# Half-k handover of the activations, a reordered first group, and a final pass in turns of four

**Profiler page.** The page is one execution under the profiler, slowest core; times in us unless marked ns, Lnnn a source line. Parts: engine busy times, 40 slices in busy tenths (PEclk is TensorE's granted clock), DMA queues, the critical chain, the costliest instruction groups (busy, mean ns, idle before and its releaser), DMA issues. The chain is left out here.

```text
span 2349.7 us, 48647 instructions
## 1 busy us (share of the span) xinstructions
PE 2147.8 (91%) x13933; PEld 1866.1 (79%) x13934; DVE 1487.2 (63%) x2691; ACT 1298.7 (55%) x2476; POOL 763.4 (32%) x750
## 2 busy tenths in 40 slices
PE   5999999999999993999999992999998999999991
PEld 5999999999999992888888881787877777777781
DVE  6666555566656664667777766676666675766662
ACT  4556556665556564455555541565556665655552
POOL 2000000000000001233334433566665666665664
PEclk9999999999999996999999995999999999999996
DMA  7111111111111114544444434777799899879873
GB/s 175 37 36 36 36 36 36 51 47 36 45 36 36 36 36 128 175 143 150 145 144 148 148 132 140 185 211 212 191 268 279 215 261 253 216 210 273 258 173 101
DMA packets 265379, 321.38 MB, mean 137 GB/s; under 512 B 86705, under 2 KB 213681, under 8 KB 265330
## 3 DMA queue, kind: packets, MB, share of 16 engines
q1 hardware_dynamic: 209874, 219.84, 28.8%
q0 software_dynamic: 55472, 101.17, 17.8%
HBM read 262.76 MB, written 147.21 MB: 174 GB/s over the span
## 5 line engine op out<-in xcount | busy, mean ns | idle before, releaser
L110 PE MATMUL proj<-u_hi,w_lo 128*128 128x256 f32 x1792 | 524.4, 293 | 28.6 <-DVE u_lo L550 12.3
L111 PE MATMUL proj<-u_lo,w_hi 128*128 128x256 f32 x1792 | 508.6, 284 | 0.0
L112 PE MATMUL proj<-u_hi,w_hi 128*128 128x256 f32 x1792 | 508.4, 284 | 0.0
L110 PEld LDWEIGHTS proj<-u_hi,w_lo 128*128 128x128 f32 x1792 | 344.8, 192 | 46.3 <-issue 39.3
L111 PEld LDWEIGHTS proj<-u_lo,w_hi 128*128 128x128 f32 x1792 | 345.1, 193 | 1.2
L112 PEld LDWEIGHTS proj<-u_hi,w_hi 128*128 128x128 f32 x1792 | 345.0, 193 | 0.0
L879 POOL MEMSET unused<- 128x660 int32 x1 | 0.6, 647 | 901.2 <-POOLq L118 901.2
L110 PE MATMUL gu<-gu_hi,x_lo 128*128 (+1 forms) x680 | 276.5, 407 | 6.3 <-DVE gu_lo L1715 6.3
L111 PE MATMUL gu<-gu_lo,x_hi 128*128 (+1 forms) x680 | 270.3, 398 | 0.0
L112 PE MATMUL gu<-gu_hi,x_hi 128*128 (+1 forms) x680 | 269.6, 396 | 0.0
L1497 POOL DMA_INDIRECT h_rows<-ys,slots x87 | 168.8, 1940 | 56.4 <-issue 25.8
(11 more groups left out here) (334 smaller groups left out, 5038.0 us busy)
## 6 DMA issues: line engine op xcount, KB each, us to landing
gu_raw<-in_w_gate SPq DMA_DIRECT2D x32, 1024.0 KB, 7.5
gu_raw<-in_w_up SPq DMA_DIRECT2D x32, 1024.0 KB, 11.3
dn_raw<-in_w_down SPq DMA_DIRECT2D x32, 1024.0 KB, 13.7
xt<-in_x SPq DMA_DIRECT2D x34, 512.0 KB, 4.7
mt<-mixT SPq DMA_DIRECT2D x34, 512.0 KB, 4.4
x_tile<-in_x SPq DMA_DIRECT2D x34, 512.0 KB, 5.1
h_rows<-h_tile SPq DMA_DIRECT2D x32, 512.0 KB, 4.2
u_rows<-u_tile SPq DMA_DIRECT2D x32, 512.0 KB, 2.7
```

Source lines behind the costliest of these rows:

```text
L110: pe.matmul(out, w_lo, x_hi, start=first, stop=False)
L111: pe.matmul(out, w_hi, x_lo, start=False, stop=False)
L112: return pe.matmul(out, w_hi, x_hi, start=False, stop=last)
```

**Timings so far.**

| quantity | value |
|---|---|
| median of 3 runs | 2355.37 us |
| the profiled execution's own time | 2351.43 us |
| its span | 2349.7 us |
| PE busy | 2147.8 us (91%) |
| DVE busy | 1487.2 us (63%) |
| ACT busy | 1298.7 us (55%) |
| POOL busy | 763.4 us (32%) |
| mean granted TensorE clock | 0.967 |

**Task.**

```python
def reference(x, norm1_g, w_in, ...):
    h = x
    u = rms_norm(h, norm1_g)
    proj = u @ w_in                                   # 1024 -> 1792: x_rnn, y_gate, q, k, v
    xr, yr, q, k, v = jnp.split(proj, SPLITS, axis=-1)
    xc = causal_depthwise_conv(xr, conv_w, conv_b)
    rnn = rg_lru(xc, w_rg, b_rg, w_ig, b_ig, lru_lambda) * gelu(yr)
    att = sliding_window_attention(q, k, v, attn_sinks)   # window 128, ALiBi, sinks
    mix = concat([rms_norm(rnn, rnn_out_g), rms_norm(att, attn_out_g)])
    h = h + mix @ w_out
    u2 = rms_norm(h, norm2_g)
    h = h + hierarchical_moe(u2, ...)   # 4 groups x 8 experts: best group, then best 2 experts in it
    return rms_norm(h, final_g)
```

**Patch.**

`u_transposed`, `u_hi_done` and `u_lo_done` count halves of k instead of whole tiles, in every group, and the first projection waits half by half. In group 0 the constants are asked for after six weight chunks are split, the next tokens after chunk 11 has been asked for, ScalarE releases the banks before its weight splits and takes squares and lambda after the splits, and VectorE does all weight splits ahead of the lambda chain and two of the slopes. A bin ending at expert 27 is added. The tail has turns of four with the indices of the first turn loaded before the expert loop and those of the next at each turn. The fill of the lists has three parts instead of four.

```diff
--- before.py
+++ after.py
@@ -54,7 +54,7 @@
 TJ = TOK // P
...
 LIST = T + P
-BINS_END = (7, 15, 23, 28, 29, 30, 31)
+BINS_END = (7, 15, 23, 27, 28, 29, 30, 31)
 BINS = len(BINS_END)
...
 KEYS = TOP + 1
@@ -192,6 +192,8 @@
             return sum(len(pieces_of(c)) for c in range(m % NSTAGE, m + 1, NSTAGE))
...
 
+        UH = 2
+        KH = KD // UH
         consts_in = sig("consts_in", 0)
...
         tables_ready, lambda_abs, lambda_exp = sig("tables_ready", 0), sig("lambda_abs", 0), sig("lambda_exp", 0)
@@ -200,8 +202,8 @@
         w_hi_done, w_lo_done = sig("w_hi_done", 0), sig("w_lo_done", 0)
...
         x_squared, rms_done, x_scaled = sig("x_squared", TJ, TJ), sig("rms_done", 1, 1), sig("x_scaled", TJ, TJ)
-        u_transposed = sig("u_transposed", TJ, TJ)
-        u_hi_done, u_lo_done = sig("u_hi_done", TJ, TJ), sig("u_lo_done", TJ, TJ)
+        u_transposed = sig("u_transposed", UH * TJ, UH * TJ)
+        u_hi_done, u_lo_done = sig("u_hi_done", UH * TJ, UH * TJ), sig("u_lo_done", UH * TJ, UH * TJ)
         v_transposed, v_taken = sig("v_transposed", 1), sig("v_taken", 1)
...
         projected, proj_taken = sig("projected", NCH), sig("proj_taken", NCH, 2)
@@ -232,15 +234,12 @@
             for j in range(TJ):
...
             sp.dma_start(g1[:], norm1_g[0].partition_broadcast(P)).then_inc(g1_in.sem, 16)
-            for m in range(NCH):
-                w_lo_done.wait(sp, 0, m - NSTAGE + 1)
-                stage_w(m)
             sp.sem_inc(a_stored.sem, 16)
...
                 for j in range(TJ):
-                    u_transposed.wait(sp, g, j + 1 - TJ)
+                    u_transposed.wait(sp, g, UH * (j + 1 - TJ))
                     x_in[j].by(sp.dma_start(xt[:, j], x_tiles[nxt * TJ + j]))
...
             def store_a(g):
@@ -253,7 +252,11 @@
                 sp.sem_inc(begun, 1)
...
 
-            load_x(1, 0)
+            for m in range(NCH):
+                w_lo_done.wait(sp, 0, m - NSTAGE + 1)
+                stage_w(m)
+                if m == NSTAGE + 5:
+                    load_x(1, 0)
             store_b(0)
...
                 load_x(sp.snap((g + 1) % NG), g)
@@ -278,6 +281,7 @@
             for t in (xr, kT, vT, carry):
...
             pool.memset(wg[:], 0.0).then_inc(const_ready.sem, 1)
+            w_hi_done.wait(pool, 0, NSTAGE)
             for dst, src in ((lam, lru_lambda), (cb, conv_b), (brg, b_rg), (big, b_ig)):
...
                             allow_slow_non_contiguous=True).then_inc(consts_in.sem, 16)
@@ -297,13 +301,16 @@
                 x_scaled.wait(pe, g, j + 1)
...
                     ins = pe.transpose((tp, sc)[j][:, k], xt[:, j, k * P:(k + 1) * P], ident[:])
-                u_transposed.by(ins)
+                    if k % KH == KH - 1:
+                        u_transposed.by(ins)
 
...
                 for k in range(KD):
+                    if m == 0 and k % KH == 0:
+                        u_lo_done.wait(pe, g, (k // KH + 1 - UH) * TJ)
                     ins = product3(pe, bank[m % 2][:, 0:TOK], w_cols(w_hi, k, m), w_cols(w_lo, k, m),
...
                 projected.by(ins)
@@ -353,13 +360,10 @@
             pe.sem_inc(pv_done.sem, 1)
...
             def group(g):
-                u_lo_done.wait(pe, g, 0)
                 for m in range(2 + G):
...
                 proj_taken.wait(pe, g, 2 + G)
-                if isinstance(g, int):
-                    pe.wait_ge(consts_in.sem, 16 * NCONST)
                 project(g, 6)
...
                 project(g, 7)
@@ -370,6 +374,8 @@
                 project(g, 10)
...
                 transpose_p(g, 0)
+                if isinstance(g, int):
+                    pe.wait_ge(consts_in.sem, 16 * NCONST)
                 gate(g, 0)
...
                 attend(g, 0)
@@ -400,9 +406,10 @@
                 x_squared.wait(a, g, TJ)
...
 
-            def take_hi(g, j):
-                u_transposed.wait(a, g, j + 1)
-                u_hi_done.by(a.activation(u_hi[:, :, j * P:(j + 1) * P], (tp, sc)[j][:], ACT.Copy))
+            def take_hi(g, j, half):
+                u_transposed.wait(a, g, UH * j + half + 1)
+                ks = slice(KH * half, KH * half + KH)
+                u_hi_done.by(a.activation(u_hi[:, ks, j * P:(j + 1) * P], (tp, sc)[j][:, ks], ACT.Copy))
 
...
                 w_staged[m % NSTAGE].wait(a, 0, staged_by(m))
@@ -412,13 +419,14 @@
             for j in range(TJ):
...
             rms(-1)
-            for j in range(TJ):
-                take_hi(-1, j)
-            for m in range(5):
-                split_hi(m)
+            for half in range(UH):
+                for j in range(TJ):
+                    take_hi(-1, j, half)
             a.sem_inc(proj_taken.sem, 2)
...
             a.sem_inc(ot_taken.sem, 1)
+            for m in range(6):
+                split_hi(m)
             def take(g, m, dst, scale=1.0):
...
                 proj_taken.by(a.activation(dst, bank[m % 2][:, 0:TOK], ACT.Copy, scale=scale))
@@ -468,9 +476,6 @@
                 first = isinstance(g, int)
...
                 if first:
-                    a.wait_ge(lambda_abs.sem, 1)
-                    a.activation(lb[:], la[:], ACT.Exp, scale=-1.0).then_inc(lambda_exp.sem, 1)
-                    split_hi(5)
                     split_hi(6)
...
                     gelu_tanh(g - 1)
@@ -481,16 +486,27 @@
                 else:
...
                 take(g, 2, qT[:, 0], scale=HD ** -0.5)
-                for j in range(TJ):
-                    if first:
-                        split_hi(9 + 2 * j)
-                        split_hi(10 + 2 * j)
-                    square_x(g, j)
-                    take(g, 3 + j, qT[:, 1 + j], scale=HD ** -0.5)
-                rms(g)
+                if first:
+                    take(g, 3, qT[:, 1], scale=HD ** -0.5)
+                    split_hi(9)
+                    split_hi(10)
+                    take(g, 4, qT[:, 2], scale=HD ** -0.5)
+                    split_hi(11)
+                    split_hi(12)
+                else:
+                    for j in range(TJ):
+                        square_x(g, j)
+                        take(g, 3 + j, qT[:, 1 + j], scale=HD ** -0.5)
+                if not first:
+                    rms(g)
+                take(g, 5, qT[:, 3], scale=HD ** -0.5)
                 if first:
                     split_hi(13)
-                take(g, 5, qT[:, 3], scale=HD ** -0.5)
+                    for j in range(TJ):
+                        square_x(g, j)
+                    rms(g)
+                    a.wait_ge(lambda_abs.sem, 1)
+                    a.activation(lb[:], la[:], ACT.Exp, scale=-1.0).then_inc(lambda_exp.sem, 1)
                 v_transposed.wait(a, g, 1)
...
                 xr_free.wait(a, g, 0)
@@ -517,8 +533,9 @@
                 a.activation(kT[:, 0:CHUNK], kT[:, TOK:], ACT.Copy)
...
                 take(g, 13, yg[:, 3])
-                for j in range(TJ):
-                    take_hi(g, j)
+                for half in range(UH):
+                    for j in range(TJ):
+                        take_hi(g, j, half)
                 proj_taken.wait(a, g, NCH)
...
                 take_gates(g, 3)
@@ -545,10 +562,11 @@
                     x_scaled.by(v.scalar_tensor_tensor(out=xt[:, j], in0=xt[:, j], scalar=rstd[:, j:j + 1], in1=g1[:],
...
 
-            def take_lo(g, j):
-                u_hi_done.wait(v, g, j + 1)
-                u_lo_done.by(v.tensor_tensor(u_lo[:, :, j * P:(j + 1) * P], (tp, sc)[j][:],
-                                             u_hi[:, :, j * P:(j + 1) * P].bitcast(F32), ALU.subtract))
+            def take_lo(g, j, half):
+                u_hi_done.wait(v, g, TJ * half + j + 1)
+                ks = slice(KH * half, KH * half + KH)
+                u_lo_done.by(v.tensor_tensor(u_lo[:, ks, j * P:(j + 1) * P], (tp, sc)[j][:, ks],
+                                             u_hi[:, ks, j * P:(j + 1) * P].bitcast(F32), ALU.subtract))
 
...
                 w_hi_done.wait(v, 0, m + 1)
@@ -559,21 +577,27 @@
             chained(v.tensor_copy(pT[:, 1], pT[:, 0].bitcast(I32)))
...
             chained(v.tensor_tensor(pT[:, 3], pT[:, 1], pT[:, 2], ALU.min))
-            for h in range(HEADS):
-                for b in range(2):
-                    chained(v.tensor_scalar(bias[:, b, h], pT[:, 3], 2.0 ** (-8.0 * (h + 1) / HEADS), None, ALU.mult))
-            chained(v.memset(bias[0:CHUNK, 0, :, 0:CHUNK], NEG))
+            def slopes(heads):
+                for h in heads:
+                    for b in range(2):
+                        chained(v.tensor_scalar(bias[:, b, h], pT[:, 3], 2.0 ** (-8.0 * (h + 1) / HEADS), None,
+                                                ALU.mult))
+
+            slopes(range(HEADS - 2))
             v.wait_ge(g1_in.sem, 16)
             scale_x(-1)
-            for j in range(TJ):
-                take_lo(-1, j)
+            for half in range(UH):
+                for j in range(TJ):
+                    take_lo(-1, j, half)
             split_lo(0)
             split_lo(1)
```

(31 more changed lines are left out.)

**Forecast.** Bounds: TensorE in the repeated groups, waits across engines at the beginning, a chain of loads, gathers and stores in the tail. 2355.4 - 12 - 7 - 19 + 1 = 2318 us; forecast 2319 us, range 2309 to 2339.

**Outcome.** Run time stayed within half a per cent, down by 0.35%.

The changed kernel takes 2346.24 us (median of 20 runs, 2341.64 to 2353.92), the kernel before 2354.38 us over 20 runs: a ratio of 0.9965, 95% interval 0.9954 to 0.9975. It is faster, by about 8 us where some 36 were forecast, and its time lies outside the range.

The account below looks back on a forecast made before the run.

Parts of the forecast that it names:

- the beginning: Group 0: products start about 4 us earlier, the 7.30 us wait goes; of some 12 us, 7 kept: -7 us.
- the tail: After the experts: early index loads, gathers from near 2307.5, four tiles in one turn, end near 2331: -19 us.
- Halves of k: Group boundaries: the first u_lo half arrives before preceding products end, removing TensorE's 11.5 us of waits; with group 0's boundary -12 us.
- 23.5: Tail: gathers start near 2307.5 us; four gathers, pairs of norms and four stores end near 2331 us.
- The price of bin and longer fill: Plan: the longer unused tile and the extra bin cost about +1 us.
- rival case of five tiles and a second turn: Tail: second turn waits for first's stores, about 23 us more; beginning gives nothing; near 2362 us; no separate chance given.
- the further 5 us: Beginning, within the rival case: late constants hold the first softmax back by a further 5 us.

**Why the prediction was wrong.**

The forecast was 2319 us; the changed kernel takes 2346.24 us, 8 us less than before where 36 were forecast. In the traces it gained 12.9 us in the first stage's groups and 7.8 behind the last block, and gave 14.6 back in the expert loop. Three steps of the forecast failed, measured on the traces against the terms of the sum: the beginning 7.3 us, the tail 11.2 and the expert loop 14.6. The last is the main cause and is in no term of the sum: the change moved SyncE's expert loop 19 instructions further on in its program, to a place where instructions are fetched again at each turn of the loop (86 packets of instructions in the whole kernel instead of 20, and 2.4 to 5.6 us at each branch back instead of 0.2). The kernel before with nothing but that displacement took 2372.37 us instead of 2356.01, and the changed kernel with the loop back at its old place 2336.01 us instead of 2346.24.

- **Halves of k: right.** It was said that TensorE's waits for u_lo (the low part of the activations), 11.5 us over 14 group boundaries, go in full: -12 us. TensorE waits for nothing there any more, and groups 1 to 15 take 12.9 us less.
- **The beginning: wrong, +0.3 instead of -7 us.** The step that failed is that of some 12 us 7 would be kept, with the first softmax at about 52 us. It was rightly said that VectorE's weight splits and the lambda chain (some thirty small operations on one parameter of the recurrence) come ahead of it. But with all splits in one row the last of them waits for its weights: it was made at 44.88 us, and the slopes and the chain, 8.3 us, and the scaling of the next tokens came behind it. That put the softmax at 57.35 us, where it was before, so the products that start 5.66 us earlier wait 6.53 us for it later. And the wait of 7.30 us that was to go came back as one of 5.82 us, because ScalarE's emptying of a bank queues behind a split whose weights are now asked for after the next tokens. With the chain moved ahead of the last two splits the softmax started at 52.32 us and group 0 ended 6.5 us earlier.
- **The tail: right in its work, wrong in its end.** It was said that four tiles are left and one turn does, which is so, and that gathers start 5 us earlier and the kernel ends near 2331 us, -19 us. Relative to the last add the gathers start 4.35 us earlier (5.12 us after it instead of 9.47), but from the first gather to the end it takes 33.7 us, where 23.5 were reckoned. The step that failed is the end: nobody asked what SyncE does behind the last store. It loaded indices for a turn that does not come, then ran through the skipped turns. Without the unused index loads it took 29.6 us, and with the wait for the stores out of the turn as well 26.1 us (2296.18 to 2322.3); the last 2.6 us above the 23.5 are not explained. The stretch gave 7.8 us instead of 19.
- **The expert loop: put at nothing without a reason, +14.6 us.** The sum has no term for it; its code is untouched, but its place in SyncE's program is not. At the turns SyncE's next index load came 4.6 to 7.6 us after the last instead of 2 to 3, the weights of an expert were asked for 5.7 us later (counted from the first block), and ScalarE waited 10.53 us for them where it had waited 1.24; the 84 blocks took 834.8 us instead of 820.2. Put back in its place the loop took 825.8 us.
- **The price of bin and longer fill: +1 us forecast**, 1.5 us measured from the first stage's last scans to the first block, the four index loads ahead of the loop included.

That these losses are most of what was missing is shown by the kernel in which the three are mended (SyncE's loop at its old place, the lambda chain ahead of the last two weight splits, no unused index loads and no wait for the stores ahead of SyncE's end) and the rest of the change kept: 2319.27 us, ratio 0.9847 to before. That it lies at the forecast itself is in part luck: in its profiled execution (2324.07 us, the slowest of its four) the tail gave 15.4 of the 19 us, and the expert loop still took 7.3 us more than before. The gain from the halves, the number of tiles and the earlier gathers were reckoned rightly. What was left out is what the change does to SyncE, which only issues: the place of its loop and its last instructions. The rival case of five tiles and a second turn did not happen; its own terms (no gain from halves and beginning, a tail of -19 + 23, +1) add up to 2360 us, or 2365 with the further 5 us, and not to 2362.

What stays open: which places in a program are good. With SyncE's loop at instruction 214 nothing was fetched again at its turns; at 233, 281 and 470 it was. And 5.7 to 7.3 us of the expert loop, with the loop in its old place, have no cause shown; most of them come at the 76th of 84 blocks, where the weights were asked for 1.7 us later and took 4.6 us longer to arrive.

**What to carry to other kernels.**

Where a loop is hundreds of instructions long on an engine, count the instructions that a change adds ahead of it on that engine, and look at the instruction queue's packets in the page before any other reading: where nothing was fetched again it had 19 or 20, and a gap "<-issue" or between two DMA issues that comes once a turn is the sign. A term for an engine that is off the critical path ends only where its last instruction ends: for the tail ask what is still issued behind the last store. And moving work earlier on one engine gains only as far as the next engine's queue reaches its own first use; here that was a chain of 8.3 us on VectorE behind its last weight split.

**What the runs showed of the hardware.**

- A SyncE loop of 305 instructions at instruction 214 of its program: 19 or 20 packets of instructions on queue 14 in the whole kernel (three kernels); at 233, 281 or 470: 86 to 88 (six kernels, but for VectorE's own case below), about five packets of 8 KB a turn, 4.4 to 8.8 us between the loads at the turn instead of 2 to 3.5, of which 2.4 to 6.5 us instead of 0.22 to 0.26 at the branch back.
- A VectorE loop of 271 instructions: at 562 or 572 no stall (nine kernels), at 573 a stall of 8.6 to 11.7 us in each of 13 turns, 133.0 us together, and 161 packets. The blocks took 954.5 us instead of 837.2. These two kernels differ in more than the one instruction ahead of the loop (also in SyncE's program and in the tail); that the instruction is the cause is the likely reading, and the kernel that differs in it alone was not run.
- The Trainium skill, "Runtime: NRT & Kernel Launch", section "Instruction fetch mechanics", gives an instruction memory refilled in blocks of 16 KiB, 256 instructions. The packets of queue 14 here are of 8 KB, and a loop 256 instructions further on than its good place, counted in the built program, was fetched again at its turns, so for the place of a loop the runs decide.
